# A hybrid attention / Fourier / recurrence step on one core: attention tables loaded in the first stage, queries turned backward per 128 tokens, the bias added in the bank

## The chip, the cores and the metric

The kernel runs on one core of a Trainium2 chip. The metric is the device time of one execution in microseconds. Three runs of the kernel before gave 1665.34, 1663.64 and 1665.82 us, median 1665.34. The profiled execution took 1663.64 us; its trace spans 1662.0 us.

## The reference

The kernel computes one step of a two-layer trunk, for 128 context tokens ("prompt") and 256 latent tokens ("sample", a grid of 4 rows by 64 columns), model width 1024, all in fp32. Each layer is a half SwiGLU, a mixer, a half SwiGLU; each sub-layer has an RMSNorm and a scale, a shift and a gate made from a conditioning vector by a large matrix (`ada_w`). The mixer of layer 0, the "even mixer", is what the change touches:

```
q, k, v, f = split(h @ w_in)                       # 8 heads of 64, and 512 Fourier channels
s_loc = q k^T / 8 + rpb[head, row offset, column offset]   # 16 columns around the query only
s_ctx = q cache_k^T / 8                            # 128 cached context keys
p = softmax([s_loc, s_ctx])
y = [p_loc v + p_ctx cache_v, real(fft2(f))] @ w_out
```

For prompt tokens the attention is plain, over the prompt's 128 keys. The mixer's outputs also include the prompt's keys and values as a new cache.

## The kernel before

The token axis T = 384 is in the free dimension, features are on the partitions. Six stages follow each other: ffn, mix0, ffn, ffn, mix1, ffn (`STAGES`). Every stage consumes its weights in chunks of up to 1 MB. SyncE loads chunk n into one of two buffers `w_raw` (L463) as soon as the low part of chunk n-2 is done (`load` waits for `s_lo`). ScalarE rounds it to a high part (`split_hi`, L636), VectorE subtracts to get the low part (`split_lo`, L993), and TensorE runs three products for each pair of tiles (`mm3`, L1547 to L1549). An ffn has 22 chunks of its first matrix (0 to 21 in the first stage) and then 16 half chunks of its second (22 to 37, 704 KB each, loaded by `load_w2`); mix0 has 8 chunks of `w_in` and 4 of `w_out`. VectorE also makes products for the modulation vectors out of `ada` tiles (`ada_half`, L1016), which GpSimd's queue loads in halves of 512 KB (L569, `load_pair`), each after the products of the half before. In the mixers TensorE makes those products itself (`ada_rows`, L1577) and the result passes through VectorE (`copy_rows`, L1035; `add_rows`, L997) and TensorE again (`ada_back`, L1586).

In the first ffn the queue order of VectorE for each tile of the first matrix is: low part two chunks ahead, SiLU product (L1208), low part of the hidden tile (L1219), the modulation products (for the last two tiles: after L1219). The first half chunk of the second matrix needs hidden tiles 0 to 10, the second half chunk needs all 22 (`s_gl`).

In mix0 the attention of 4 head pairs is cut into 24 units: (pair, what, head of the pair), where what 0 is the prompt and 1, 2 the two blocks of 128 sample queries. So 16 units have the table. A unit is in turn: scores on TensorE into bank 5 (L1855 local, L1858 bias, L1859 cached keys); maximum, negation on VectorE (L1291, L1292); exponential on ScalarE (L766); reciprocal and scaling on VectorE (L1294, L1295); turn by TensorE into bank 6 (L1867); copy to SBUF by ScalarE (L760); values on TensorE (L1882). The units are set among the k steps of the projections by hand (`MIX0_UNITS`): unit t puts the turn of unit t-1 and the scores of unit t between two steps.

The bias table `bias` (per head 128 x 6 x 64) is read straight from `na_rpb` by 16 DMAs with a window that runs backward over the queries, so row p of the table belongs to query 127-p. That is why L1858 multiplies it by an antidiagonal matrix `anti` while it accumulates into the bank. What lies outside the 16 columns is set to -1e30 by four GpSimd instructions (`window`, L593). `load_mix0` (L486 ff.) issues three loads (cached keys, cached values, Fourier tables, together 1.28 MB) and the 16 bias loads (96 KB each), after the wait for all of the first stage's products and after chunk 2 of mix0; GpSimd runs the windows after the second pair of `ada` loads in mix0.

Of the kernel before, what the change touches and what calls it, by code (L numbers as in the profile page):

```python
# [21 lines left out]
ALU = mybir.AluOpType  # L22
ACT = mybir.ActivationFunctionType
AX = mybir.AxisListType.X

P = 128
# [34 lines left out]
BW = P // COL_GROUPS  # L61
IN_BLOCK = 5
C_ID = 0
C_ANTI = C_ID + P
C_MEAN = C_ANTI + P
C_MEANH = C_MEAN + P
C_SEL = C_MEANH + P
C_ID32 = C_SEL + 2
# [8 lines left out]
def shape_constants():  # L77

    c = np.zeros((P, C_END), np.float64)
    c[:, C_ID:C_ID + P] = np.eye(P)  # L80
    c[:, C_ANTI:C_ANTI + P] = np.eye(P)[::-1]
    c[:, C_MEAN:C_MEAN + P] = 1.0 / D
    c[:, C_MEANH:C_MEANH + P] = 1.0 / P
    for j in range(COL_GROUPS):
        c[32 * j:32 * j + 2, C_SEL:C_SEL + 2] = np.eye(2)
    s = np.arange(P)[:, None]
    s, t = s % BW, np.arange(BW)[None, :]
    c[:, C_ID32:C_ID32 + BW] = s == t
    for lv in range(IN_BLOCK):
        w = 1 << lv  # L90
        c[:, C_MASK + lv * BW:C_MASK + (lv + 1) * BW] = (s // (2 * w) == t // (2 * w)) & (s // w != t // w)
    n = np.arange(P)
    ang = 2 * np.pi * ((n[:, None] * n[None, :]) % P) / P
    c[:, C_DG:C_DG + P] = np.cos(ang)
    c[:, C_DG + P:C_DG + 2 * P] = np.sin(ang)
    c[:, C_DT128:C_DT128 + P] = np.cos(ang) / np.sqrt(NP_ * P)
    c[:, C_DT128 + P:C_DT128 + 2 * P] = -np.sin(ang) / np.sqrt(NP_ * P)
    k = np.arange(NS_)
    for tt in range(2):
        a = 2 * np.pi * (((tt * P + n)[:, None] * k[None, :]) % NS_) / NS_  # L100
        at = C_DT256 + tt * 2 * NS_
        c[:, at:at + NS_] = np.cos(a) / np.sqrt(NS_ * P)
        c[:, at + NS_:at + 2 * NS_] = -np.sin(a) / np.sqrt(NS_ * P)
    return c.astype(np.float32)
# [37 lines left out]
def build(nc, x_prompt, x_sample, cache_k, cache_v, state_hgrn, c, c_ctx, ada_w, ada_b, norm_g,  # L142
# [5 lines left out]
    with ExitStack() as ctx:  # L148
# [33 lines left out]
        gg = sb("gg", [P, FT, 2, T], F32R)  # L182
        ident = cst[:, C_ID:C_ID + P]
        rb = ps[6]
        anti = cst[:, C_ANTI:C_ANTI + P]

        silu_a = [sb(f"silu_a{i}", [P, T]) for i in range(2)]
        g_raw = [sb(f"g_raw{i}", [P, T]) for i in range(2)]
# [12 lines left out]
        kT = at("kT", [P, 4, T])  # L201
        vtok = at("vtok", [P, TB, NAW])
        fT = at("fT", [P, 4, T])
        bias = at("bias", [P, HEADS, SLOTS, GRID_W])
        ck = at("ck", [P, NAW])
        ckT = at("ckT", [P, 4, P])
        cv = at("cv", [P, NAW])
        dft = at("dft", [P, C_END - C_DG])
        nk = at("nk", [P, NAW])
        prob = [at(f"prob{i}", [P, T]) for i in range(3)]  # L210
        probT = [at(f"probT{i}", [P, T]) for i in range(2)]
# [1 line left out]
        assert arena[0] + 2 * 24 * 4 <= SBUF_END  # L213
        ssum = at("ssum", [P, 24])
        srec = at("srec", [P, 24])
        ab = xf[:, :, :].rearrange("p k t -> p (k t)").rearrange("p (b g c) -> p b g c", b=TB, g=4)

        QUADS = 4
# [200 lines left out]
        def y_stage(tb):  # L419

            return w_raw[tb // 2][:, tb % 2 * D:(tb % 2 + 1) * D]

        def blk(ap, lv):
            return ap.rearrange("p (b two w) -> p b two w", two=2, w=1 << lv)

# [18 lines left out]
        def _(sp):  # L444
# [41 lines left out]
            def load_mix0():  # L486


                sp.wait_ge(s_used, BASE[1])
                sp.dma_start(ck[:, :], cache_k[0, 0].rearrange("t h d -> t (h d)")).then_inc(s_kv, 16)  # L490
                sp.dma_start(cv[:, :], cache_v[0, 0].rearrange("t h d -> t (h d)")).then_inc(s_kv, 16)
                sp.dma_start(dft[:, :], consts[:, C_DG:C_END]).then_inc(s_kv, 16)

                for half in range(2):
                    for head in range(HEADS):
                        row = head * RPB_R + ROWS + half
                        src = bass.AP(tensor=na_rpb.tensor, offset=row * RPB_C + WIN_C - 1 - (GRID_W - 1),
                                      ap=[[1, GRID_W], [RPB_C, SLOTS], [1, GRID_W]])  # L500
                        sp.dma_start(bias[half * GRID_W:(half + 1) * GRID_W, head, :, :], src).then_inc(s_rpb, 16)
# [12 lines left out]
            for s, (kind, layer, j) in enumerate(STAGES):  # L514
                n0 = BASE[s]
                if kind == "ffn":
                    w1, w2 = ffn_w1[layer, j // 2], ffn_w2[layer, j // 2]
                    first = 1 if s == 0 else 0
                    with sp.Fori(first, FT // 2) as i:
                        for slot in range(2):  # L520
                            load_w1(n0 + 2 * i + slot, slot, w1, (2 * i + slot) * P)
                    with sp.Fori(0, KT) as i:
                        for half in range(2):
                            load_w2(n0 + FT + 2 * i + half, half, w2, half, i * P)
                else:
# [5 lines left out]
                        cols = [part * D + pair * 256 for pair, part in HG_ORDER]  # L531
                    for i, col in enumerate(cols):
                        load_square(n0 + i, i % 2, w_in[0], col)
                        if kind == "mix0" and i == 2:
                            load_mix0()
                    for i in range(4):
                        load_square(n0 + n_in + i, i % 2, w_out[0], 256 * i)

# [15 lines left out]
        def _(pool):  # L554
# [40 lines left out]
                                        channel_multiplier=sign).then_inc(s_bias, 1)  # L595


            for i in range(n_pairs[1]):
                load_pair(pair_at[1] + i + 1, (pair_at[1] + i + 1) // per_layer, 1)
                if i == 1:  # L600
                    pool.wait_ge(s_rpb, 16 * 2 * HEADS)
                    for n_sel in range(4):
                        window(n_sel)
            def block_products(pair):
                b = pair % 2
                pool.wait_ge(s_dec, 2 * pair + 2)
# [24 lines left out]
        def _(act):  # L631
# [95 lines left out]
            def mix0(s):  # L727
                n0 = BASE[s]

                def copy_chunk(i):  # L730
# [9 lines left out]
                    elif part == 0:  # L740
                        for h2 in range(2):
                            rows = slice(HD * h2, HD * h2 + HD)
                            for e, b in enumerate((b0, b1)):
                                last = nc.scalar.activation(qz[rows, h2, 2 * half + e, :], b[rows, 0:T], ACT.Copy,
                                                            scale=HD ** -0.5)
                    else:
                        dst = (None, kT, None, fT)[part]
# [4 lines left out]
                def unit(t):  # L752

                    if 0 < t <= 24:
                        u = t - 1
                        width = NP_ if units[u][2] == 0 else T
                        act.wait_ge(s_tr, u + 1)
                        if u >= 2:
                            act.wait_ge(s_pv, u - 1)
                        nc.scalar.activation(probT[u % 2][:, 0:width], turned[:, 0:width], ACT.Copy).then_inc(s_pt, 1)  # L760
                    if t < 24:
                        width = NP_ if units[t][2] == 0 else T
                        act.wait_ge(s_mx, t + 1)
# [218 lines left out]
        def _(dve):  # L982
# [300 lines left out]
            def mix0(s):  # L1283
                n0 = BASE[s]

                def unit(t):

                    if t < 24:
                        width = NP_ if units[t][2] == 0 else T
                        dve.wait_ge(s_sc, t + 1)  # L1290
                        link(nc.vector.reduce_max(smax[:, t:t + 1], scored[:, 0:width], AX))  # L1291
                        nc.vector.tensor_scalar(smax[:, t:t + 1], smax[:, t:t + 1], -1.0, None, ALU.mult).then_inc(s_mx, 1)  # L1292
                        dve.wait_ge(s_exp, t + 1)
# [249 lines left out]
        def _(pe):  # L1543
# [297 lines left out]
            def mix0(s):  # L1841
                n0 = BASE[s]

                def scores(u):
# [7 lines left out]
                        return  # L1852
                    b = what - 1
                    q = qz[:, h2, pair, NP_ + b * P:NP_ + (b + 1) * P]
                    nc.tensor.matmul(scored[:, 0:NS_], q, kT[:, pair, NP_:T], start=True, stop=False)  # L1855

                    tab = bias[:, 2 * pair + h2, 2 - 2 * b:6 - 2 * b, :].rearrange("p r c -> p (r c)")
                    nc.tensor.matmul(scored[:, 0:NS_], anti, tab, start=False, stop=True)  # L1858
                    nc.tensor.matmul(scored[:, NS_:T], q, ckT[:, pair, :], start=True, stop=True).then_inc(s_sc, 1)  # L1859

                def turn(u):
# [86 lines left out]
                for i in range(2, 8):  # L1948

                    def between(k, i=i):  # L1950
# [4 lines left out]
                        if k in MIX0_UNITS[i]:  # L1955
                            if MIX0_UNITS[i][k] == 0:
                                pe.wait_ge(s_ckv, 1)
                                pe.wait_ge(s_qz, 2)
                                pe.wait_ge(s_bias, 4)
                            unit(MIX0_UNITS[i][k])  # L1960
                        if (i, k) == (6, 5):
                            turn_keys()
# [272 lines left out]
```

## Time and profile before

| | |
|---|---|
| median of 3 runs | 1665.34 us (1663.64 to 1665.82) |
| profiled execution | 1663.64 us, span 1662.0 us |
| first ffn, about 50 to 326 us | TensorE busy nearly throughout |
| mix0, about 326 to 515 us | TensorE 178.7 us busy of 189 |
| busy over the span | PE 97%, PEld 94%, DVE 67%, ACT 41%, POOL 9% |

PE is TensorE, PEld its weight loads, DVE VectorE, ACT ScalarE, POOL GpSimd, SPq the DMA queue of SyncE. TensorE's busy time counts pipelined instructions one over the other, so it says where it idled but not how near it is to its peak. The order in which to read it: which engine the chain that ended last runs through; then who TensorE waited for within the stage that changes; then, for each step that is moved, the rows of the place it goes to.

### The profile page before, as it was taken

What the parts mean: (1) busy time and instruction counts of PE and PEld (TensorE: products, weight loads), DVE (VectorE), ACT (ScalarE), POOL (GpSimd) and SP (SyncE); (2) the same over time, 40 slices, a digit from 0 to 9 for tenths busy, and PEclk for the clock granted to TensorE, in tenths of its full rate; (3) what the DMA queues carried; (4) which work ended last, traced back from release to release, by engine and by line L of the source; (5) the groups of instructions that cost most, each with busy time, mean ns of one, the idle gap of its engine ahead of it and who ended that gap; (6) DMA issues with size and microseconds to landing.
All of it is one profiled execution on the core that took longest, in us unless ns stands there. A gap on an engine that the chain in (4) does not pass through costs nothing.

```text
span 1662.0 us, 29412 instructions
## 1 busy us (share of the span) xinstructions
PE 1608.9 (97%) x11138; PEld 1557.3 (94%) x11138; DVE 1110.8 (67%) x1942; ACT 678.6 (41%) x913; POOL 144.9 (9%) x196
## 2 busy tenths in 40 slices
PE   5999999989999999999999999999999989999998
PEld 3999999978889999999999999989999889999997
DVE  4788876654546888866788886566677768743333
ACT  3444422434325434322544432266666534444223
POOL 0000000031010100000000000003122000000000
PEclk8999999999999999999999999999999999999999
DMA  9666656675334666556466655554232334544342
GB/s 315 177 189 177 189 161 169 197 202 191 126 101 139 194 188 182 173 159 171 126 196 182 188 166 173 170 172 156 92 114 84 109 102 139 164 127 126 105 124 88
DMA packets 349452, 261.88 MB, mean 158 GB/s; under 512 B 15305, under 2 KB 326978, under 8 KB 349378
## 3 DMA queue, kind: packets, MB, share of 16 engines
q1 hardware_dynamic: 326178, 191.09, 39.8%
q0 software_dynamic: 18432, 67.12, 12.7%
q10 hardware_dynamic: 4768, 2.62, 0.5%
q8 instruction: 54, 0.88, 0.2%
q14 instruction: 20, 0.16, 0.0%
HBM read 257.65 MB, written 3.15 MB: 157 GB/s over the span
## 4 chain that ended last, share of the span: by engine, by line
PE 88%; DVE 5%; ACT 2%; SPq 2%; issue 1%; DMA 1%; POOL 1%; DVEq 0%; POOLq 0%; ACTq 0%
PE bank L1547 25%; PE bank L1549 25%; PE bank L1548 24%; PE bank L1701 2%; PE bank L1565 1%; DVE w_lo L993 1%; PE bank L1577 1%; PE bank L1715 1%; PE bank L1716 1%; PE bank L1706 1%; SPq L508 1%; PE bank L1688 1%; POOL bias L593 1%; ACT w_hi L636 1%; DMA first_ada<-in_ada_w 1%
## 5 line engine op out<-in xcount | busy, mean ns | idle before, releaser
L993 DVE TENSOR_TENSOR w_lo<-w_raw,w_hi 128x2048 fp32r<-128x2048 f32 (+1 forms) x188 | 391.3, 2081 | 317.5 <-ACT w_hi L636 316.1
L1547 PE MATMUL bank<-xh,w_hi 128*128 128x384 f32 x1568 | 533.4, 340 | 4.6 <-DVE w_lo L993 3.4
L1549 PE MATMUL bank<-xh,w_lo 128*128 128x384 f32 x1568 | 524.6, 335 | 0.0
L1548 PE MATMUL bank<-xl,w_hi 128*128 128x384 f32 x1568 | 524.3, 334 | 0.0
L636 ACT ACTIVATE w_hi<-w_raw 128x2048 fp32r<-128x2048 f32 (+1 forms) x188 | 325.5, 1731 | 271.4 <-PE bank L1549 262.9
L1547 PEld LDWEIGHTS bank<-xh,w_hi 128*128 128x128 f32 x1568 | 294.4, 188 | 9.7 <-issue 7.1
L1548 PEld LDWEIGHTS bank<-xl,w_hi 128*128 128x128 f32 x1568 | 294.6, 188 | 0.4
L1549 PEld LDWEIGHTS bank<-xh,w_lo 128*128 128x128 f32 x1568 | 294.3, 188 | 0.0
L1016 DVE SCALAR_TENSOR_TENSOR acc<-ada,cond,acc 128x256 f32<-128x256 f32 x644 | 283.3, 481 | 9.8
L1547 PE MATMUL bank<-gg,w_hi 128*128 128x384 f32 x768 | 261.3, 340 | 0.0
L1549 PE MATMUL bank<-gg,w_lo 128*128 128x384 f32 x768 | 258.5, 337 | 0.0
L1548 PE MATMUL bank<-gg,w_hi 128*128 128x384 f32 x768 | 258.4, 336 | 0.0
L569 POOL DMA_DIRECT2D ada<-in_ada_w x128 | 96.0, 751 | 1185.9 <-DVE acc L1016 916.3
L698 ACT ACTIVATE gg<-g_raw 128x384 f32 (+1 forms) x88 | 46.3, 526 | 254.2 <-DVE g_raw L1208 254.2
L1547 PEld LDWEIGHTS bank<-gg,w_hi 128*128 128x128 f32 x768 | 144.2, 188 | 1.8 <-issue 1.8
L1548 PEld LDWEIGHTS bank<-gg,w_hi 128*128 128x128 f32 x768 | 144.3, 188 | 0.0
L1549 PEld LDWEIGHTS bank<-gg,w_lo 128*128 128x128 f32 x768 | 144.1, 188 | 0.0
L695 ACT ACTIVATE silu_a<-bank 128x384 f32<-128x384 f32 x88 | 43.3, 492 | 192.0 <-PE bank L1549 176.6
L1219 DVE TENSOR_TENSOR gg<-g_raw,gg 128x384 f32 (+1 forms) x88 | 48.7, 553 | 15.2 <-ACT gg L698 15.2
L695 ACT ACT_TABLE_LOAD x40 | 51.3, 1283 | 0.7
L682 ACT ACTIVATE xh<-xf,prm 128x128 fp32r<-128x128 f32 x96 | 37.8, 447 | 27.9 <-DVE xf L1129 13.9
L1208 DVE TENSOR_TENSOR g_raw<-silu_a,bank 128x384 f32<-128x384 f32 x88 | 48.1, 547 | 0.0
(203 smaller groups left out, 1622.1 us busy)
## 6 DMA issues: line engine op xcount, KB each, us to landing
w_raw<-in_ffn_w SPq DMA_DIRECT2D x176, 512.0 KB, 5.0
ada<-in_ada_w POOLq DMA_DIRECT2D x128, 512.0 KB, 4.0
w_raw<-in_mix_w_in SPq DMA_DIRECT2D x56, 512.0 KB, 4.6
w_raw<-in_ffn_w SPq DMA_DIRECT2D x64, 384.0 KB, 3.7
w_raw<-in_ffn_w SPq DMA_DIRECT2D x64, 320.0 KB, 4.1
first_ada<-in_ada_w SPq DMA_DIRECT2D x8, 1024.0 KB, 12.7
w_raw<-in_mix_w_out SPq DMA_DIRECT2D x16, 512.0 KB, 4.6
bias<-in_na_rpb SPq DMA_DIRECT2D x16, 96.0 KB, 7.2
```

What stands on the lines that cost most here:

```text
L569: pool.dma_start(ada[half][:, :, :], src[:, half * 4:half * 4 + 4, bass.ds(col, 256)]).then_inc(s_adaw[half], 16)
L636: nc.scalar.activation(w_hi[slot][:, 0:size], w_raw[slot][:, 0:size], ACT.Copy).then_inc(s_hi, 1)
L682: last = nc.scalar.activation(xh[:, k, a:b], xf[:, k, a:b], ACT.Identity, bias=prm[:, prm_tile(m, 0) + k, cnd:cnd + 1])
L695: nc.scalar.activation(silu_a[slot][:, :], ps[2 * slot][:, 0:T], ACT.Silu).then_inc(s_sa, 1)
L698: nc.scalar.activation(gg[:, bass.ds(cc, 1), 0, :].rearrange("p a t -> p (a t)"), g_raw[slot][:, :], ACT.Copy).then_inc(s_gh, 1)
L993: nc.vector.tensor_tensor(w_lo[slot][:, 0:size], w_raw[slot][:, 0:size], w_hi[slot][:, 0:size].bitcast(F32), ALU.subtract).then_inc(s_lo, 1)
L1016: ins = nc.vector.scalar_tensor_tensor(acc[:, cnd, :], ada[half][:, k, :], scalar, acc[:, cnd, :], ALU.mult, ALU.add)
L1208: nc.vector.tensor_tensor(g_raw[slot][:, :], silu_a[slot][:, :], ps[2 * slot + 1][:, 0:T], ALU.mult).then_inc(s_gm, 1)
L1219: nc.vector.tensor_tensor(gg[:, bass.ds(cc, 1), 1, :].rearrange("p a t -> p (a t)"), g_raw[slot][:, :], gg[:, bass.ds(cc, 1), 0, :].rearra ...
L1547: nc.tensor.matmul(out, ah, bh, start=first, stop=False)
L1548: nc.tensor.matmul(out, ah, bl, start=False, stop=False)
L1549: return nc.tensor.matmul(out, al, bh, start=False, stop=last)
```

## The change

`load_mix0` is issued in the first ffn, between the last load of the first matrix (chunk 21) and the first of the second (chunk 22), and no longer waits for the stage's end; the tables get places in SBUF of their own. The four windows run on GpSimd right after the first stage's `ada` loads. The queries are written backward within each 128 tokens (ScalarE writes with a step of -1), so that scores stand in the table's order; the antidiagonal matrix and L1858 are gone, VectorE adds the table to the bank ahead of the maximum, and the turned probabilities are written backward, which restores the order. The first of these additions waits for the windows; TensorE no longer does.

```
@@ constants: C_ANTI and its 128 columns of consts are gone
-        C_ANTI = C_ID + P
-        anti = cst[:, C_ANTI:C_ANTI + P]
@@ SBUF: bias, ck, cv, dft no longer among the mixer's other tiles
+        arena[0] = max(arena[0], nc.sbuf_base)
+        bias = at("bias", [P, HEADS, SLOTS, GRID_W])
+        ck = at("ck", [P, NAW])
+        cv = at("cv", [P, NAW])
+        dft = at("dft", [P, C_END - C_DG])
@@
+        def backward(ap):
+            blocks = ap.rearrange("p (b q) -> p b q", q=P)
+            return bass.AP(tensor=blocks.tensor, offset=blocks.offset + P - 1,
+                           ap=[blocks.ap[0], blocks.ap[1], [-1, P]])
@@ SyncE
             def load_mix0():
-                sp.wait_ge(s_used, BASE[1])
                 sp.dma_start(ck[:, :], ...
@@
                             load_w1(n0 + 2 * i + slot, slot, w1, (2 * i + slot) * P)
+                    if s == 0:
+                        load_mix0()
                     with sp.Fori(0, KT) as i:
@@
-                        if kind == "mix0" and i == 2:
-                            load_mix0()
@@ GpSimd
+            pool.wait_ge(s_rpb, 16 * 2 * HEADS)
+            for n_sel in range(4):
+                window(n_sel)
             for i in range(n_pairs[1]):
                 load_pair(pair_at[1] + i + 1, (pair_at[1] + i + 1) // per_layer, 1)
-                if i == 1:
-                    pool.wait_ge(s_rpb, 16 * 2 * HEADS)
-                    for n_sel in range(4):
-                        window(n_sel)
@@ ScalarE
-  last = nc.scalar.activation(qz[rows, h2, 2 * half + e, :], b[rows, 0:T], ACT.Copy, scale=HD ** -0.5)
+  last = nc.scalar.activation(backward(qz[rows, h2, 2 * half + e, :]),
+                              b[rows, 0:T].rearrange("p (b q) -> p b q", q=P), ACT.Copy, scale=HD ** -0.5)
@@
-  nc.scalar.activation(probT[u % 2][:, 0:width], turned[:, 0:width], ACT.Copy).then_inc(s_pt, 1)
+  nc.scalar.activation(backward(probT[u % 2][:, 0:width]),
+                       turned[:, 0:width].rearrange("p (b q) -> p b q", q=P), ACT.Copy).then_inc(s_pt, 1)
@@ VectorE, unit(t)
+                        if units[t][2]:
+                            pair, h2, what = units[t]
+                            if t == 2:
+                                dve.wait_ge(s_bias, 4)
+                            tab = bias[:, 2 * pair + h2, 4 - 2 * what:8 - 2 * what, :].rearrange("p r c -> p (r c)")
+                            link(nc.vector.tensor_tensor(scored[:, 0:NS_], scored[:, 0:NS_], tab, ALU.add))
@@ TensorE, scores(u)
-                    nc.tensor.matmul(scored[:, 0:NS_], q, kT[:, pair, NP_:T], start=True, stop=False)
-                    tab = bias[:, 2 * pair + h2, 2 - 2 * b:6 - 2 * b, :].rearrange("p r c -> p (r c)")
-                    nc.tensor.matmul(scored[:, 0:NS_], anti, tab, start=False, stop=True)
+                    nc.tensor.matmul(scored[:, 0:NS_], q, kT[:, pair, NP_:T], start=True, stop=True)
@@
-                                pe.wait_ge(s_bias, 4)
```

## Rows read from the trace of the kernel before

**Rows 1.** The page's chain that ended last: share of the span by engine and line.
```profile
PE 88%; DVE 5%; ACT 2%; SPq 2%; issue 1%; DMA 1%; POOL 1%; DVEq 0%; POOLq 0%; ACTq 0%
```
**Rows 2.** Waits of TensorE, 325 to 515 us: who for whom, total us, times, longest.
```profile
PE bank L1547 <- DVE w_lo L993: 2.2, 1, 2.2
PE bank L1850 <- POOL bias L593: 1.5, 1, 1.5
PE bank L1867 <- DVE prob L1295: 1.4, 2, 1.0
```
**Rows 3.** SyncE's timeline, 200 to 520 us: start, length, what, count.
```profile
310.97 13.91 SPq L463 DMA_DIRECT2D w_raw<-in_mix_w_in  x6
...
326.74 20.56 SPq L501 DMA_DIRECT2D bias<-in_na_rpb  x16
347.34 41.11 SPq L463 DMA_DIRECT2D w_raw<-in_mix_w_in  x10
```
**Rows 4.** ScalarE's timeline at chunk 3 of mix0; in brackets idle time and releaser.
```profile
356.14 1.91 ACT L636 ACTIVATE w_hi<-w_raw 128x2048 fp32r<-128x2048 f32 x1 [6.74 <-DMA w_raw<-in_mix_w_in]
```
**Rows 5.** The chain in order of time, 320 to 405 us: start, length, piece.
```profile
376.21 0.43 PE bank L1858 x2
```
**Rows 6.** VectorE's timeline in mix0: a low part, two scalings of probabilities.
```profile
358.09 3.55 DVE L993 TENSOR_TENSOR w_lo<-w_raw,w_hi 128x2048 fp32r<-128x2048 f32 x1 [5.08 <-ACT w_hi L636]
...
444.64 0.42 DVE L1295 TENSOR_SCALAR prob<-prob,srec 128x384 f32<-128x384 f32 x1
...
462.17 0.42 DVE L1295 TENSOR_SCALAR prob<-prob,srec 128x384 f32<-128x384 f32 x1
```
**Rows 7.** TensorE's timeline: two turns of probabilities.
```profile
445.12 0.55 PE L1867 MATMUL bank<-cst,prob 128*128 128x128 f32 x3 [0.33 <-DVE prob L1295]
...
465.09 0.55 PE L1867 MATMUL bank<-cst,prob 128*128 128x128 f32 x3
```
**Rows 8.** DMA queues, 342 to 346 us: packets, MB, share of 16 engines.
```profile
q1 hardware_dynamic: 1737, 0.43, 70.5%
```
**Rows 9.** SyncE's timeline, 195 to 215 us: loads of chunks 21 and 22.
```profile
202.29 9.27 SPq L463 DMA_DIRECT2D w_raw<-in_ffn_w  x4
```
**Rows 10.** ScalarE's timeline, 222 to 232 us.
```profile
223.31 1.38 ACT L636 ACTIVATE w_hi<-w_raw 128x1408 fp32r<-128x1408 f32 x1
...
231.70 0.49 ACT L695 ACTIVATE silu_a<-bank 128x384 f32<-128x384 f32 x1 [4.33 <-PE bank L1549]
```
**Rows 11.** VectorE's timeline, 200 to 265 us.
```profile
224.72 1.63 DVE L993 TENSOR_TENSOR w_lo<-w_raw,w_hi 128x1408 fp32r<-128x1408 f32 x1 [1.02 <-ACT w_hi L636]
...
233.49 1.62 DVE L993 TENSOR_TENSOR w_lo<-w_raw,w_hi 128x1408 fp32r<-128x1408 f32 x1 [1.45 <-ACT w_hi L636]
...
236.17 0.56 DVE L1219 TENSOR_TENSOR gg<-g_raw,gg 128x384 fp32r<-128x384 f32 x1 [0.59 <-ACT gg L698]
```
**Rows 12.** GpSimd's timeline, 180 to 350 us: loads of `ada` halves.
```profile
223.87 0.75 POOL L569 DMA_DIRECT2D ada<-in_ada_w  x1 [7.20 <-DVE acc L1016]
...
309.97 0.75 POOL L569 DMA_DIRECT2D ada<-in_ada_w  x1 [10.31 <-DVE acc L1016]
```
**Rows 13.** VectorE's timeline, 296 to 328 us: the end of the first ffn.
```profile
314.95 1.63 DVE L993 TENSOR_TENSOR w_lo<-w_raw,w_hi 128x1408 fp32r<-128x1408 f32 x1 [4.00 <-ACT w_hi L636]
...
318.02 3.52 DVE L1090 TENSOR_TENSOR xf<-xf 128x384 f32<-128x384 f32 x6
321.64 2.29 DVE L993 TENSOR_TENSOR w_lo<-w_raw,w_hi 128x2048 fp32r<-128x2048 f32 x1
325.41 0.74 DVE L1189 SCALAR_TENSOR_TENSOR x<-bank,hgate,x 128x128 f32<-128x128 f32 x2 [1.48 <-PE bank L1549]
```
**Rows 14.** Groups by shape, 326 to 515 us: count, busy us, mean ns, idle.
```profile
L760 ACT ACTIVATE probT<-bank 128x384 f32<-128x384 f32 x16 | 7.9, 491 | 23.4 <-PE bank L1867 23.4
```
**Rows 15.** The windows by their line: count, ns min/median/max, first and last start.
```profile
L593 POOL TENSOR_SCALAR_AFFINE_SELECT bias<-bias x4: 2445/2456/4387, 354.5 to 364.1; 64x2304 f32<-64x2304 f32 x4
```
**Rows 16.** Busy time by stretch: length, busy us (count) per engine, granted clock, DMA share, GB/s.
```profile
515.00:520.00 5.00, 3.54 (x12) 3.27 (x13) 3.47 (x11) 3.84 (x8) 0.00 (x0) 0.50 0.00 0
```

More of the change, by code:

```diff
@@ L63 @@
 C_ID = 0
-C_ANTI = C_ID + P
-C_MEAN = C_ANTI + P
+C_MEAN = C_ID + P
 C_MEANH = C_MEAN + P
@@ L80, in shape_constants @@
     c[:, C_ID:C_ID + P] = np.eye(P)
-    c[:, C_ANTI:C_ANTI + P] = np.eye(P)[::-1]
     c[:, C_MEAN:C_MEAN + P] = 1.0 / D
@@ L203, in build @@
         fT = at("fT", [P, 4, T])
-        bias = at("bias", [P, HEADS, SLOTS, GRID_W])
-        ck = at("ck", [P, NAW])
         ckT = at("ckT", [P, 4, P])
-        cv = at("cv", [P, NAW])
-        dft = at("dft", [P, C_END - C_DG])
         nk = at("nk", [P, NAW])
@@ L215, in build @@
         srec = at("srec", [P, 24])
+        arena[0] = max(arena[0], nc.sbuf_base)
[3 more added lines that the diff above has]
+        dft = at("dft", [P, C_END - C_DG])
+        assert arena[0] <= SBUF_END
         ab = xf[:, :, :].rearrange("p k t -> p (k t)").rearrange("p (b g c) -> p b g c", b=TB, g=4)
@@ L743, in copy_chunk @@
                             for e, b in enumerate((b0, b1)):
-                                last = nc.scalar.activation(qz[rows, h2, 2 * half + e, :], b[rows, 0:T], ACT.Copy,
+                                last = nc.scalar.activation(backward(qz[rows, h2, 2 * half + e, :]),
+                                                            b[rows, 0:T].rearrange("p (b q) -> p b q", q=P), ACT.Copy,
                                                             scale=HD ** -0.5)
```

## The prediction

> **What bounds the kernel now.** Read first the chain of waits by engine [rows 1]: 88% of it is TensorE. A change pays only where TensorE waits, where it has an instruction less, or, in the wrong direction, where something moved makes it wait in a stage that was full. So the second view is who TensorE waited for in mix0 [rows 2]: 2.2 us for the low part of a weight chunk, 1.5 us for the windows, 1.4 us for scaled probabilities. The first has its cause on the queue of SyncE: the loads of chunk 2 end at 324.88, the tables follow, and only at 347.34 is the queue free for chunk 3 [rows 3], which ScalarE awaits for 6.74 us, until 356.14 [rows 4]. Third come the rows of the place that the loads move to, the turn from the first to the second matrix of the first ffn, where TensorE never pauses and the question is how much slack the chunks have.
>
> **Gain in mix0, waits.** Without the table loads chunk 3 is asked for some 5 us earlier, its low part no longer holds TensorE (2.2), and the first unit waits for no windows (1.5): 3.7 us [rows 2]. I bound it by 3.2 and 4.2: waits of some 0.3 us for modulation rows sit just behind and may grow or go.
>
> **Gain in mix0, the bias product.** Each of the 16 units with a table loses a product that holds TensorE for 0.43 us [rows 5]: 16 x 0.43 = 6.9 us at most. In its place VectorE adds 128x256 in the bank, plus one link. No row shows an addition that writes a bank; the nearest are six linked additions of 128x384 in 3.52 us, 0.59 each [rows 13], by length 0.39 each. I take 0.46 and keep 0.39 and, for the unseen bank write, 0.9. The addition lies in the chain scores, maximum, exponential, scaling, turn. A unit keeps its 0.43 only if its turn comes later than the scaling by more than the addition. Unit 16's scaling starts at 444.64 and takes 0.42 [rows 6], its turn at 445.12 had waited 0.33 [rows 7]: here the addition cancels what is saved. Unit 20's scaling ends at 462.59 [rows 6], its turn comes at 465.09 [rows 7]: all is kept. Walking the 16 units so, with VectorE's other work in its order, I find units 2, 4, 5, 9, 20, 21 and 22 keep all (3.0 us), units 8, 11 and 14 a part (0.4 together), and units 3, 10, 15, 16, 17 and 23 nothing or slightly less (-0.1); 3 and 10 because VectorE goes from the scaling to a 2.3 us low part that TensorE or the next unit awaits. Sum 3.3 us, with ends 6.9 (nothing late) and, at an addition of 0.9, -2.
>
> **The backward writes.** Eight of queries, 24 of probabilities, on ScalarE. The trace has no step of -1. A 128x384 copy takes 0.491 [rows 14]; its mate, the exponential of the next unit, comes over 1 us later, so up to twice that is hidden by the wait for the maximum. I take 0, with ends 0 and +1 us. The page "SBUF — State Buffer" of the Trainium skill (section "Door 1: The DMA port swizzle") says that accesses within one 16-byte line go at full bandwidth; a backward walk stays in its line, so by the page too it would cost nothing, and no row here shows it.
>
> **Cost in the first ffn, the queue of SyncE.** Chunk 21 is asked for at 202.29, two DMAs that take 0.9 to issue, and chunk 22 some 8 us later, when the low part of chunk 20 is ready (these are the four loads of [rows 9]). Now 19 DMAs stand between. Their place before is almost the same picture: the two DMAs of a 1 MB chunk end at 324.88, the tables follow, the next chunk is asked for at 347.34 [rows 3] and landed at 356.14 [rows 4], 31.3 us after the first was issued. Put at 203.2 this lands chunk 22 at 234.5; less 0.9 because it has 704 KB, plus 1.5 because three `ada` halves are loaded there, every 8 to 9 us (the last of the three at 223.87 [rows 12]), where two ran before: 235.1. A count by bytes gives less: 2.4 MB of chunk and wide tables in the 7.9 us they took before, the first `ada` half 1.5, then 16 x 64 x 6 = 6144 packets of 256 B at 1737 per 4 us [rows 8], 14.2 us, with 1 us of start and two `ada` halves 3, and chunk 22 in 3.5 to 4: 233.3 to 233.9. I take 234. Ends: 229.8 (no `ada` slows the tables) and 235.5.
>
> Then the order of the engines. Chunk 22 landed lets its high part start, which was at 223.31 [rows 10], and its low part end 3.04 us later, at 226.35 [rows 11]; so it now ends at 237.0. TensorE came to chunk 22 at 231.5 (its last product of chunk 21 frees ScalarE at 231.70 [rows 10]) and idles 5.5 us. But VectorE's queue was held too: behind this low part stand two hidden tiles, 4 us of modulation products and the low part of chunk 23. From the end of the low part (226.35) to where the next could start (233.49 less 1.45 of waiting) are 5.69 us, and from that start to the last hidden tile (236.17 + 0.56) 3.24 [rows 11], together 8.93. The second half chunk needs that tile, so TensorE starts chunk 23 at 237.0 + 8.9 = 245.9, where it did at 237.2. **The stall is 8.8 us** (chunk 22's own part 5.5, then 3.3 more). Ends: 4.6 and 10.4. Later chunks have VectorE's 5.5 us or so inside their 33 products (5.7 us), as before.
>
> Here a page of the Trainium skill speaks the other way. "DMA: Bandwidth & Descriptors" (section "Why small descriptors are slow (HBM only)") gives a 256-byte descriptor 11 cycles where 8 move data. By that the 1.57 MB of the bias table would take some 6 us at the 0.35 MB per us of wide transfers, chunk 22 would land 9 us earlier, and the stall would vanish. The row above disagrees: 0.43 MB in 4 us. I go by the row; what comes of the rule is the first rival.
>
> **Cost at the end of the first ffn.** After the `ada` load at 309.97 [rows 12] GpSimd runs four windows of 2.45 us. In mix0 a window and a low part met: the low part took 3.55 [rows 6] where one alone takes 2.29 [rows 13], and the longest window 4.39 [rows 15], as if each waited for the other whole. The Trainium skill's page "SBUF — State Buffer" (section "Who interferes with whom") says so of VectorE instructions with two SBUF inputs; by the page those that read a bank go free. From 310.8 the windows end at 313.3, 315.9, then the low part of 314.95 waits 0.9 and holds the third window to 319.85; the sums of squares, due at 318.02, start about 319.95, let the fourth in (to 322.55 or so) and end at 325.8; the low part behind them ends at 328.1; the last residual, at 325.41 [rows 13], comes at 328.1: **2.7 us**, since all that follows (norm, first products) hangs on it. Ends 0 (waits fall into the 1.48 us of idle or the fourth window waits) and 3.5.
>
> **Clock.** Where TensorE idled most of 515 to 520 us the granted clock was 0.50, the lower level of 1.2 GHz [rows 16]. A 5.5 us idle may do the same; but a slower chunk 22 only fills the 3.3 us of waiting behind it. I take +0.6, ends 0 and 2.5. The constants' smaller first load: -0.2, ends -0.3 and 0.
>
> **The sum.** 1663.64 - 3.7 - 3.3 + 8.8 + 2.7 + 0.6 - 0.2 = 1668.5. The profiled execution is 1.7 under the median of the runs shown; on the median the same +4.9 gives **1670**.
>
> **The rivals.** (1) The tables fit into the first ffn: they stream faster with nothing else on the queues, stall 1 or less, windows hidden: 1665.3 - 3.7 - 3.3 + 1 = 1659 to 1661, faster. It decides at the landing of chunk 22: at 225 or before there is no stall. For it: half the DMA time of that stretch is idle, and the move takes 20 us of queue off a stage that waited for it. Against: the issue of 16 DMAs took 20.56 us [rows 3] and their packets were not short of engines (70%, [rows 8]), so idle engines don't help. (2) The stall comes, but the windows cost nothing, VectorE having slack: 1667. Against it stands the exclusive pair of rows above. (3) The chain of the units loses: an addition of 0.9 us or slow backward writes, so that units lose 2 instead of gaining 3.3, or the clock adds: 1676. For it: VectorE is in the chain in six units already. (4) The change doesn't do what it says for the product: TensorE's 0.43 are free but all late; that is the end at 0 inside these.
>
> **How the numbers follow.** Forecast 0.48 (own range 1667 to 1674), rival 1 0.19, rival 2 0.20, rival 3 0.13. A measurement of this kernel can tell some 0.2%, 3.3 us: faster is below 1662.0, slower above 1668.7. Slower: 0.43 + 0.02 + 0.12 = 0.57; same: 0.05 + 0.02 + 0.18 + 0.01 = 0.26; faster 0.17. The range, 1662 to 1676, leaves out most of rival 1 and the end of rival 3.
>
> **What would show it.** In the changed profile: the 19 issues on SyncE between about 203 and 225; ScalarE waiting for a load ahead of the high part of a 1408 chunk, until about 234; two TensorE gaps, about 5.5 and 3.3 us, near 231 and 243; chunk 24 and later at their old pace. At the end of that ffn, low parts and sums of squares stretched beside windows, and a residual later than TensorE's last product by more than before. In mix0 no gap ahead of chunk 3 or the first score, the stage shorter by 7 us, more turns with a wait of 0.2 to 0.4 for L1295, and a copy L760 of about 0.49. I am wrong in the first place if the 1408 high part starts by 225, in the second if the windows' times are 2.45 and the residual is on time, in the third if the addition takes over 0.6.

## The result, and the profile after

The changed kernel takes 1672.08 us (median of 17 runs, 1668.67 to 1678.65) against 1665.82 us (17 runs beside them, 1662.73 to 1673.63). The ratio is **1.0037, 95% interval 1.0025 to 1.0049**: slower by 6 us. Forecast were 1670, a range of 1662 to 1676, and "slower" as the likeliest of the three. The profiled execution has a span of 1668.1 us, 6.1 more than before.

The chain of the changed kernel by engine, to be laid beside [rows 1]: TensorE gives up four points, two of them to VectorE and one each to SyncE's queue and to ScalarE.

```profile
PE 84%; DVE 7%; SPq 3%; ACT 3%; issue 2%; DMA 1%; ACTq 0%; DVEq 0%; POOL 0%
```

Where the time went is read best at fixed marks that both kernels have, from VectorE's and ScalarE's timelines: the last low part of a whole chunk in the first ffn (216.93 before), the low part of its last half chunk (314.95 in [rows 13]), its last residual (325.41 there), the first query copy of mix0 (342.99), and the first square root of the next norm (514.30). Between them lie the chunks around the moved loads, the end of the first ffn, the norm with the first products of mix0, and mix0. The table was worked out from those rows, for the kernels below too; it gives the difference to before in us.

```
                     ahead   chunks   end of ffn   norm    mix0     sum
after                 -0.2      7.9          2.0    3.2    -7.2     5.6
e1 units only          1.1      0.4          0.2    0.0    -2.2    -0.5
e2 windows back        6.1      8.2          0.2    0.0    -1.4    13.2
e3 moves only          0.7      8.3          2.0    1.5    -4.1     8.4
e4 norm kept busy      0.3      8.3          2.0    2.0    -7.5     5.1
e5 tables spread       5.8      0.4          1.9    1.6    -7.7     2.1
e6 half the tables     0.5      1.4          1.9    3.2    -7.2    -0.2
e7 both spread         0.4     -0.0         -0.0    1.3    -7.3    -5.6
e8 moves spread        0.8     -0.0          0.0    0.0    -4.5    -3.7
```

The column "ahead" lies before any edit acts, but for the smaller load of constants. The other columns have their scatter too: one profile stands for each kernel, and e1, which moves nothing in the first ffn, shows 0.4 and 0.2 there. The profiled executions of e2 and e5 happened to come there some 6 us late, so those two are compared by their other columns and by their medians.

**The tables on SyncE's queue.** The timeline of SyncE, 195 to 260 us (start, length, what, count). The 16 table loads hold the queue for 18 us, and only behind them is the next chunk asked for:

```profile
202.05 1.00 SPq L469 DMA_DIRECT2D w_raw<-in_ffn_w  x2
203.26 1.06 SPq L495 DMA_DIRECT2D ck<-in_cache_k  x1
...
205.31 18.00 SPq L506 DMA_DIRECT2D bias<-in_na_rpb  x16
223.66 32.04 SPq L469 DMA_DIRECT2D w_raw<-in_ffn_w  x12
```

ScalarE's high part of chunk 22, in brackets the idle time before it and what ended it. The load landed at 233.2, where the high part had run at 223.31 [rows 10]:

```profile
233.22 1.38 ACT L640 ACTIVATE w_hi<-w_raw 128x1408 fp32r<-128x1408 f32 x1 [10.05 <-DMA w_raw<-in_ffn_w]
```

VectorE from there, to be laid beside [rows 11]: the low part of chunk 22, that of chunk 23 and the last hidden tile.

```profile
234.63 1.62 DVE L999 TENSOR_TENSOR w_lo<-w_raw,w_hi 128x1408 fp32r<-128x1408 f32 x1 [11.17 <-ACT w_hi L640]
...
241.87 1.62 DVE L999 TENSOR_TENSOR w_lo<-w_raw,w_hi 128x1408 fp32r<-128x1408 f32 x1
...
244.55 0.56 DVE L1225 TENSOR_TENSOR gg<-g_raw,gg 128x384 fp32r<-128x384 f32 x1 [0.59 <-ACT gg L702]
```

Who TensorE waited for, 190 to 340 us (us in total, times, longest). Two waits for data in this place, 4.9 and 0.9, though 7.9 us are lost:

```profile
PE bank L1559 <- DVE w_lo L999: 4.9, 1, 4.9
PE bank L1653 <- ACT xf L656: 2.4, 1, 2.4
PE bank L1559 <- DVE gg L1225: 0.9, 1, 0.9
```

The rest stands in the stretches: length, busy us (count) of TensorE, its weight loads, VectorE, ScalarE and GpSimd, granted clock, DMA share, GB/s. After the idle one the granted clock was 0.51, the lower level of 1.2 GHz, and TensorE did 15 products in 5 us, where it did 31 just before the idle:

```profile
226.00:231.00 5.00, 5.00 (x31) 5.00 (x30) 0.00 (x0) 0.00 (x0) 0.00 (x0) 1.00 0.93 255
231.00:236.00 5.00, 0.42 (x3) 0.10 (x1) 1.37 (x1) 1.38 (x1) 0.00 (x0) 0.81 0.62 158
236.00:241.00 5.00, 4.69 (x15) 4.69 (x16) 4.31 (x11) 2.17 (x3) 0.00 (x0) 0.51 0.53 145
```

**The windows at the end of the ffn.** GpSimd's timeline, and the windows by their line (count, ns min/median/max), against 2445 to 4387 in [rows 15]:

```profile
318.49 11.71 POOL L598 TENSOR_SCALAR_AFFINE_SELECT bias<-bias 64x2304 f32<-64x2304 f32 x4
```

```profile
L598 POOL TENSOR_SCALAR_AFFINE_SELECT bias<-bias x4: 2445/2596/3719, 318.5 to 327.5; 64x2304 f32<-64x2304 f32 x4
```

VectorE's timeline beside them. The six linked sums take 5.63 us where they took 3.52 [rows 13], and the residual that all that follows hangs on comes 12.46 behind the low part, not 10.46:

```profile
322.63 2.38 DVE L999 TENSOR_TENSOR w_lo<-w_raw,w_hi 128x1408 fp32r<-128x1408 f32 x1 [4.00 <-ACT w_hi L640]
...
327.34 5.63 DVE L1096 TENSOR_TENSOR xf<-xf 128x384 f32<-128x384 f32 x6
332.89 2.29 DVE L999 TENSOR_TENSOR w_lo<-w_raw,w_hi 128x2048 fp32r<-128x2048 f32 x1
335.09 0.74 DVE L1195 SCALAR_TENSOR_TENSOR x<-bank,hgate,x 128x128 f32<-128x128 f32 x2
```

**The norm.** The stretches from the wait for that residual on. The idle one is followed by two at the lower level, and there the first products of mix0 run:

```profile
332.00:337.00 5.00, 2.52 (x17) 2.15 (x15) 3.80 (x5) 0.72 (x2) 0.00 (x0) 0.95 0.13 31
337.00:342.00 5.00, 4.12 (x26) 2.53 (x25) 1.03 (x4) 2.52 (x4) 1.52 (x2) 0.50 0.62 197
342.00:347.00 5.00, 4.41 (x15) 4.45 (x16) 5.00 (x16) 3.53 (x9) 0.00 (x0) 0.53 0.54 192
```

**mix0.** TensorE's waits, 325 to 525 us, beside [rows 2]. The 2.2 for a low part and the 1.5 for the windows are gone; the waits for scaled probabilities have grown from 1.4 in 2 to 3.7 in 6:

```profile
PE bank L1876 <- DVE prob L1307: 3.7, 6, 1.2
PE bank L1589 <- DVE prm L1003: 1.8, 3, 1.4
```

The groups by shape (count, busy us, mean ns, idle): the addition in the bank, and the turned probabilities written backward, 491 ns before [rows 14]:

```profile
L1302 DVE TENSOR_TENSOR bank<-bank,bias 128x256 f32<-128x256 f32 x16 | 6.9, 431 | 15.8 <-PE bank L1868 15.8
L765 ACT ACTIVATE probT<-bank 128x384 f32<-128x384 f32 x16 | 7.8, 490 | 19.8 <-PE bank L1876 19.8
```

### The profile page after: what moved, and what is told of

Its sections match the earlier page's. It is cut to its first block, busy times and chain, and to the rows that moved or that the text cites. A ratio compares the mean times of both kernels' runs of the same rounds, so it can differ in the third digit from the quotient of the medians.

```text
span 1668.1 us, 29364 instructions
## 1 busy us (share of the span) xinstructions
PE 1606.9 (96%) x11106; PEld 1555.2 (93%) x11106; DVE 1119.3 (67%) x1958; ACT 677.7 (41%) x913; POOL 144.6 (9%) x196
## 4 chain that ended last, share of the span: by engine, by line
PE 84%; DVE 7%; SPq 3%; ACT 3%; issue 2%; DMA 1%; ACTq 0%; DVEq 0%; POOL 0%
PE bank L1559 24%; PE bank L1561 23%; PE bank L1560 23%; DVE w_lo L999 2%; PE bank L1713 2%; PE bank L1577 1%; ACT w_hi L640 1%; SPq L506 1%; PE bank L1589 1%; PE bank L1718 1%; SPq L513 1%; PE bank L1700 1%; PE bank L1728 1%; PE bank L1727 1%; SPq L469 1%
```

## The experiments

Diffs are against the changed kernel. Ratios are to the kernel before, timed beside each: its median was 1667.62 us beside e1 to e4, and 1666.82 us beside e5 to e8.

### e1: the units changed, loads and windows in their old place

```
                 def load_mix0():
+                sp.wait_ge(s_used, BASE[1])
...
-                    if s == 0:
-                        load_mix0()
...
+                        if kind == "mix0" and i == 2:
+                            load_mix0()
...
                 load_pair(pair_at[1] + i + 1, (pair_at[1] + i + 1) // per_layer, 1)
+                if i == 1:
+                    pool.wait_ge(s_rpb, 16 * 2 * HEADS)
+                    for n_sel in range(4):
+                        window(n_sel)
```

> The changed units alone (queries and probabilities backward, table added in the bank), with the table loads and the windows back in mix0 where they were. My theory: the loss of the whole change comes from the two moves, and the units gain by themselves, 3.0 us by the trace after (16 x 0.43 us of TensorE, less what the added 0.43 us of VectorE gives back where a turn waits for the scaling), and another 1 to 1.5 us, since the first unit no longer waits for the windows on TensorE and the first addition comes some 10 us later: 4 to 4.5 us faster than before. Rival: the units gain nothing, the addition only takes the place of the product in the chain, and all of what mix0 gained came from the moves: within 1 us of before.

Measured: 1665.13 us, ratio 0.9988 (0.9972 to 1.0003), which is not clear of no change at all; the parts are read from the rows. The three columns between "ahead" and mix0 are within 0.4 of before, so all of the loss there belongs to the moves. But mix0 gained 2.2 us only, half of what was expected. TensorE's waits in mix0 say why, with a releaser that cost 0.3 before:

```profile
PE bank L1591 <- DMA ada<-in_ada_w: 4.6, 2, 3.8
```

GpSimd's timeline before, then in e1, with the windows and the modulation weights in one queue:

```profile
354.45 12.10 POOL L593 TENSOR_SCALAR_AFFINE_SELECT bias<-bias 64x2304 f32<-64x2304 f32 x4
366.50 1.51 POOL L569 DMA_DIRECT2D ada<-in_ada_w  x2
```

```profile
356.18 12.03 POOL L599 TENSOR_SCALAR_AFFINE_SELECT bias<-bias 64x2304 f32<-64x2304 f32 x4
368.16 1.52 POOL L575 DMA_DIRECT2D ada<-in_ada_w  x2
```

The two loads behind the windows can't be issued before 368.16, and TensorE reaches the products that want them earlier than before: neither the windows (1.5) nor the low part of chunk 3 (2.2) holds it on the way. The wait for the windows has moved to VectorE; the low part came in time because, in this profile, the 16 tables left SyncE's queue after 17.7 us and not after 20.6, which no edit of e1 explains. So the 3.7 us of those two waits came back as 4.6 at the products. Behind it the granted clock was 0.72 from 372 to 378 us, where it was 1.00 before.

### e2: the change, with only the windows back in mix0

The diff is the last part of that of e1.

> The whole change, but the four windows run again after the second pair of loads in mix0. My theory: the table loads alone cost 7.9 us in the first ffn (low part 22 about 10 us late, then the hidden tile), while at the end of that ffn the residual is on time, and the clock stays at 2.4 GHz there: the 2.0 us of shared waiting and 3.2 us of slow clock go, 5.2 us in all; mix0 pays at most 1.5 us for a low part beside a window and a later load of modulation weights. Against before: +7.9 - 7.2 + 1 = +1 to +2.5 us, 4 to 5 faster than the change. Rival (the windows cost nothing, the idle there comes from something else that moved, such as the later loads): the same as the change, +6.

Measured: 1674.91 us, ratio 1.0037 (1.0022 to 1.0052). A miss: 4 to 5 us less than the change were expected. The end of the ffn and the norm cost 0.2 and 0.0 us here, against 2.0 and 3.2 in the change: with the windows gone the residual is in time and the clock stays up. But mix0 gains only 1.4 where the change gains 7.2, and by the ratio nothing is won over the change. VectorE's timeline at the end of the ffn, undisturbed as in [rows 13]; then who TensorE waits for in mix0; then GpSimd's timeline:

```profile
332.35 3.52 DVE L1097 TENSOR_TENSOR xf<-xf 128x384 f32<-128x384 f32 x6
...
339.96 0.74 DVE L1196 SCALAR_TENSOR_TENSOR x<-bank,hgate,x 128x128 f32<-128x128 f32 x2 [1.58 <-PE bank L1562]
```

```profile
PE bank L1590 <- DMA ada<-in_ada_w: 4.7, 2, 2.6
```

```profile
369.02 10.78 POOL L598 TENSOR_SCALAR_AFFINE_SELECT bias<-bias 64x2304 f32<-64x2304 f32 x4
379.75 1.51 POOL L574 DMA_DIRECT2D ada<-in_ada_w  x2
```

And the stretch behind that wait, at a granted clock of 0.58:

```profile
384.00:390.00 6.00, 3.87 (x25) 2.57 (x24) 1.21 (x5) 0.73 (x3) 1.49 (x2) 0.58 0.68 217
```

So the windows have a price in either place. In mix0 it had been covered by the waits of 2.2 and 1.5 us, which are gone here. Of the nearly 6 us that mix0 gains less than in the change, 4.1 stand as a longer wait for `ada` (4.7 against 0.6); the slow stretch behind it is the likely rest, not taken apart.

### e3: the moves alone, units of before

```
+    c[:, C_ANTI:C_ANTI + P] = np.eye(P)[::-1]
...
-                        if units[t][2]:
...
-                            link(nc.vector.tensor_tensor(scored[:, 0:NS_], scored[:, 0:NS_], tab, ALU.add))
...
+                    tab = bias[:, 2 * pair + h2, 2 - 2 * b:6 - 2 * b, :].rearrange("p r c -> p (r c)")
+                    nc.tensor.matmul(scored[:, 0:NS_], anti, tab, start=False, stop=True)
```

The two backward writes of ScalarE are plain ones again.

> The two moves alone, with the units of before (antidiagonal product, forward writes). If the parts add up: +7.9 stall, +5.2 at the end of the first ffn, -4.1 of waits in mix0: +9 us against before. If the units are what costs time in mix0, this kernel is faster than the changed one.

Measured: 1673.94 us, ratio 1.0041 (1.0026 to 1.0057). The stall is there again (8.3 us), and so is the late residual (2.0), but the norm lost 1.5 us where 3.2 had been put; by the marks the sum is 8.4 us, by the ratio 6.8, against the 9 expected. mix0 gains 4.1 us, by the waits alone; the change gains 7.2, so the new units are worth 3.1. TensorE's waits, 200 to 525 us: the one at chunk 22, and in mix0 those for probabilities, at their 1.4 of before:

```profile
PE bank L1548 <- DVE w_lo L994: 5.2, 1, 5.2
...
PE bank L1868 <- DVE prob L1296: 1.4, 2, 1.1
```

### e4: the change, with nine idle products in the norm

```
                 mean_part(m, 0)
+                if m == 1:
+                    busy(ps[0], 5)
                 mean_part(m, KT - 1)
+                if m == 1:
+                    busy(ps[0], 2)
...
+            def busy(bank, n):
+
+                for _ in range(n):
+                    nc.tensor.matmul(bank[:, 0:T], ident, cst[:, 0:T], start=True, stop=True)
```

Two more stand behind the spreading of the norm's result. The nine products are read by nobody.

> The whole change, and in the norm between the first ffn and mix0 nine products 128x128x384 of constants into a bank that nobody reads, in three places where TensorE waits (5 ahead of the second mean, 2 ahead of the modulation products, 2 behind the spread). They add nothing to the result. If the 3.2 us between the late residual (+2.0 over the shift) and the first low products (+5.2 over it) are the clock, and it falls because TensorE stood idle, then the granted clock stays at 1.00 there and the kernel is 2 to 3 us faster than the change. If the clock falls anyway (it looks at what came before, or the filling is too thin) it is within 1 us of the change or slower by the products. If those 3.2 us were not the clock but ScalarE or VectorE, the same.

Measured: 1670.55 us, ratio 1.0023 (1.001 to 1.0036). The stretches that were at 0.50 and 0.53 in the change:

```profile
337.00:342.00 5.00, 5.00 (x37) 3.19 (x36) 0.19 (x1) 2.24 (x3) 0.56 (x1) 1.00 0.65 210
342.00:347.00 5.00, 4.83 (x24) 3.98 (x24) 4.99 (x16) 3.50 (x9) 0.97 (x2) 1.00 0.67 205
```

The clock stayed at its upper level, 2.4 GHz, and the norm lost 2.0 us, not 3.2. These 2.0 are there by the first product of mix0 (343.43, so 7.4 us behind the residual, where it was 5.4 before) and don't grow after it. At a full clock the likeliest cause is the fillers themselves: the first five take 3.47 us and stand in front of the second mean. So the fillers cost about what they give back. e3 and e5, without them, lost only 1.5 and 1.6 us in the norm, and by its time this kernel is 0.14% or 2.3 us faster than the change, with intervals that overlap: that the fillers gain anything is not shown. What e4 shows is that the 3.2 us of the change go with the lower clock: in the stretches where TensorE was kept busy the clock did not fall.

### e5: tables in pairs behind chunks 24 to 31, windows as in the change

```
+                        for i in range(KT):
+                            for half in range(2):
+                                load_w2(n0 + FT + 2 * i + half, half, w2, half, i * P)
+                                for b in range(2):
+                                    at_ = 0 + 2 * (2 * i - 2 + half) + b
+                                    if i and at_ < 2 * HEADS:
+                                        load_table(at_)
```

`load_table` issues one of the 16 loads; the block of 16 is taken out of `load_mix0`.

> The whole change, but the 16 table loads are issued in pairs behind each of the chunks 24 to 31 of the first ffn, not in a block ahead of chunk 22 (the three wide loads stay there); windows as in the change. My theory: the queue of SyncE in front of chunk 22 is the stall, each pair costs a later chunk 1.8 us of queue where it has some 6 us: chunk 22 lands in time, the stall of 7.9 us and the slow clock behind it are gone, what stays is the cost of the windows at the end of that ffn (2.0 late residual, up to 3.2 of clock): 7 to 8 us faster than the change, 1 to 2 us faster than before. Rival (the small transfers slow every chunk wherever they run, since their packets share the engines): the stall is only spread, at most 3 us faster than the change.

Measured: 1663.65 us, ratio 0.9985 (0.9973 to 0.9997). The stall is gone (0.4 us, as in e1, which moves no loads), although the three wide loads still stand ahead of chunk 22: the 16 small ones were the cause. The high part of chunk 22 (start less the 5.8 us of "ahead": 223.4, as before) waits for no load, and a pair of tables takes 1.38 us on SyncE's queue (the three after it 1.28 to 2.60):

```profile
229.16 1.38 ACT L651 ACTIVATE w_hi<-w_raw 128x1408 fp32r<-128x1408 f32 x1
```

```profile
233.22 1.38 SPq L507 DMA_DIRECT2D bias<-in_na_rpb  x2
```

The late residual stays, with 5.63 for the six sums. The same 16 loads cost 7.5 us more as a block than in pairs (7.9 less 0.4); by the ratios 0.52% or 8.7 us.

### e6: eight tables ahead of chunk 22, eight in pairs

As e5, with `range(8)` as the block and 8 in place of 0 in `at_`.

> Half the dose: 8 of the table loads in a block ahead of chunk 22, the other 8 in pairs behind chunks 24 to 27. A table load took 18.0 / 16 = 1.1 us of queue, so chunk 22 should land 9 us earlier than in the change, at about 224.5 against the 225.3 from which a delay begins. My theory: no or under 1 us of stall, so within 1 us of the kernel with all of them in pairs. If the cost were in proportion to the number of loads and not in what exceeds the slack, half the stall, 4 us, is left.

Measured: 1663.67 us, ratio 0.9988 (0.9976 to 0.9999). Chunk 22 landed at 227.0, 3.7 later than it was used before (0.5 of it stand in the column "ahead"), and 1.4 us are lost:

```profile
206.26 10.30 SPq L507 DMA_DIRECT2D bias<-in_na_rpb  x8
```

```profile
227.01 1.38 ACT L651 ACTIVATE w_hi<-w_raw 128x1408 fp32r<-128x1408 f32 x1 [3.11 <-DMA w_raw<-in_ffn_w]
```

Here a load took 1.29 us of queue, more than the 1.1 that I had put, and chunk 22 came 6.2 us earlier than in the change, not 9: hence the 1.4 us where under 1 was expected. By its time this kernel can't be told from e5. With eight loads 1.4 us and with sixteen 7.9: there is slack first, and then each load costs, as the working by the landing of chunk 22 had it.

### e7: tables in pairs, windows one by one behind modulation loads

As e5, and on GpSimd:

```
-            for n_sel in range(4):
-                window(n_sel)
...
+            with pool.Fori(pair_at[0] + 1, last - 1) as p:
+                load_pair(p, 0, 0)
             pool.wait_ge(s_rpb, 16 * 2 * HEADS)
+            load_pair(last - 1, 0, 0, ((), (0,)))
+            load_pair(last, 0, 0, ((1,), (2, 3)))
```

The last argument names the windows that follow the one and the other half's load.

> The loads in pairs as in the kernel above, and the windows one behind each of the last three halves of modulation weights in the first ffn (two behind the last), so that no two stand beside the sums of squares at its end. My theory: no stall, no late residual (the last window ends 0.2 to 1 us ahead of the sums), clock at 2.4 GHz, all of mix0's gain: against before -7 us, -12 to -13 against the change. If the windows' cost comes with any place in the first ffn (VectorE short of time there), 2 or more us of it are left. If the clock at the start of mix0 is chance, its 3.2 us stay.

Measured: 1659.57 us, **ratio 0.9959 (0.9946 to 0.9971)**. It beats both kernels, before by 7 us and the changed one by 0.78% or 13 us. GpSimd's timeline shows the windows 11 to 12 us apart, and VectorE's the end of the ffn as it was in [rows 13]:

```profile
287.56 2.80 POOL L583 TENSOR_SCALAR_AFFINE_SELECT bias<-bias 64x2304 f32<-64x2304 f32 x1
...
299.75 2.76 POOL L583 TENSOR_SCALAR_AFFINE_SELECT bias<-bias 64x2304 f32<-64x2304 f32 x1
...
310.86 5.40 POOL L583 TENSOR_SCALAR_AFFINE_SELECT bias<-bias 64x2304 f32<-64x2304 f32 x2
```

```profile
315.36 2.37 DVE L1014 TENSOR_TENSOR w_lo<-w_raw,w_hi 128x1408 fp32r<-128x1408 f32 x1 [4.00 <-ACT w_hi L655]
...
319.18 3.52 DVE L1111 TENSOR_TENSOR xf<-xf 128x384 f32<-128x384 f32 x6
...
325.82 0.74 DVE L1210 SCALAR_TENSOR_TENSOR x<-bank,hgate,x 128x128 f32<-128x128 f32 x2 [0.92 <-PE bank L1576]
```

The last two windows still stretch one low part (2.37, alone 1.63), and it costs nothing: 4 us of idle stand before it. e7 both separates the windows and sets them earlier, clear of the sums; which of the two does it was not taken apart.

One part of the forecast failed: the clock. The norm lost 1.3 us with its residual on time. The same stretch of the norm in e7, then in e8, where nothing was lost:

```profile
327.00:332.00 5.00, 4.01 (x28) 2.60 (x28) 1.08 (x4) 2.58 (x5) 1.52 (x2) 0.66 0.57 184
```

```profile
327.00:332.00 5.00, 3.13 (x31) 2.38 (x32) 2.05 (x7) 3.75 (x7) 1.52 (x2) 1.00 0.69 222
```

### e8: the moves of e7, units of before

The moves of e7 with the edits of e3.

> The same two placings (loads in pairs, windows singly) with the units of before: antidiagonal product, forward writes. My theory: the moves done so give mix0's waits back, 3.7 to 4.2 us faster than before, and the units add 3 us to that in the kernel above. If the units gain only through what the moves take away (their first addition), this kernel is as fast as the one above.

Measured: 1661.58 us, ratio 0.9974 (0.9962 to 0.9985). The moves alone, well placed, give 4 us. Between e7 and e8 lie the units alone: 2.0 us by the medians, 0.15% or 2.5 us by the ratios, 2.8 us in mix0. The intervals of the two ratios overlap a little, so the rows in mix0, where e3 and the change differ by 3.1 in the same way, are the better evidence.

## Why the prediction was right, point by point

- **Landing of chunk 22**: 234 predicted, 233.2 measured. The count by bytes (233.3 to 233.9) was the nearer of the two ways. The row of [rows 8] held against the rule of the Trainium skill, "DMA: Bandwidth & Descriptors", section "Why small descriptors are slow (HBM only)": in the changed kernel 16 loads took 18 us of queue, where that rule had made some 6 of them, and rival 1, which needed a landing by 225, is out.
- **Stall**: 8.8 predicted, 7.9 measured, 8.3 in e3; gone in e5. From the end of the low part to the last hidden tile 8.86 us passed (8.93 predicted). The picture of two gaps was half right. The first, 5.5 predicted, was 4.9. The second, predicted at 3.3, shows as 0.9, because chunk 22 ran at the lower clock: its products started 0.32 us apart until 240.9, where 0.17 is the full pace, and some 14 of them filled 2.1 us. As the prediction said, a slower chunk 22 costs nothing of its own.
- **End of the ffn**: 2.7 predicted, 2.0 measured. The order was as told (low part held, sums stretched, next low part late, residual late); that the windows are the cause is shown by e2 and e7, where windows elsewhere give 0.2 and 0.0. The longest window was 3.72 us, so the pair waited less than by its whole length each time. The trace (a low part 2.38 against 1.63, six sums 5.63 against 3.52) agrees with the Trainium skill, "SBUF — State Buffer", section "Who interferes with whom", where VectorE instructions with two SBUF inputs and GpSimd instructions that read SBUF get in each other's way.
- **Clock: the term that was mis-sized**: 0.6 predicted, 3.2 measured in the norm in this profile. The prediction looked for the clock at chunk 22, and the dear place was the norm, where a residual 2.0 late was followed by two stretches at 0.50 and 0.53. The row that it went by was itself one of a norm: 515 to 520 us before is the norm behind mix0. It was also misread, TensorE being busy for 3.54 of those 5 us and not idle for most of them [rows 16]. So the trace of before already showed a norm with a lower clock, and the sum had no such term. Of the runs with the late residual all four without fillers lost 1.5 to 3.2 us there (change, e3, e5, e6). Of those without it, before, e1, e2 and e8 lost none, at a granted clock of 1.00 throughout; e7 lost 1.3 with no late residual, so a part is chance, and one profile each can't split it. That each loss is one of the clock is shown; that the late residual brings it down is likely and not shown. The end given was 2.5; 3.2 lies beyond it.
- **Waits in mix0**: -3.7 predicted; -4.1 in e3.
- **Units**: -3.3 predicted; -3.1 (change less e3), -2.8 (e7 less e8). Full price would have been 6.9. Of the 3.8 not gained, 2.3 stand as longer waits for probabilities (1.4 to 3.7, the longest 1.2 where 0.2 to 0.4 was predicted); the other 1.5, and which of the 16 units lost, were not followed. Addition 0.431 us (0.46 with its link, 0.9 was the upper end); backward copies 490 ns against 491: rival 3's first half is out.
- **Constants**: -0.2, and -0.2 at the first mark, which is inside what chance does there.
- **Sum**: by the same order 7.9 + 2.0 + 3.2 - 7.2 - 0.2 makes 5.6 before rounding, against 4.9 predicted. What the marks leave, 0.5 to the span and 0.6 to the medians, is inside the scatter. The way, the places and the two costs of the moves were right by their mechanism. That the sum came so near was in part luck: the stall was put 0.9 too high, the end of the ffn 0.7 too high and the clock 2.6 too low, and these largely cancel.

Two expectations behind the prediction failed for one reason. I priced the windows by what they do to VectorE, and not by what stands behind them on GpSimd. In the changed kernel the loads behind them wait for the norm anyway; in mix0 they do not (e1, e2). The chain of before couldn't show it, as earlier waits covered it; its timeline could: the `ada` pair at 366.50 behind the 12.10 us of windows (shown under e1).

## What to carry to other kernels

Work that is moved off a stage that waits is paid in the stage that receives it, and here the price hung on how and where it was laid, not on its sum: 16 loads in one block ahead of a chunk cost 7.9 us and in pairs behind later chunks 0.4; four windows in one block beside the sums made a residual 2.0 us late, and apart and earlier they did not. Size of piece and place were changed together in both, so which counts for more is open; e6 shows only that a block of half the size cost much less than half. So cut what is moved into pieces, and lay each where its queue has idle time behind it, ahead of nothing that is due. And when a wait is removed, look which later ones on the same queue it had covered.

## What the hardware showed that I had not expected

- A load of 96 KB in packets of 256 B held SyncE's queue for 1.13 us in a block of 16 (18.00 / 16), for 1.29 in a block of 8 and in the pairs of e5 for 0.64 to 1.30 (the first four took 1.38, 1.28, 1.71 and 2.60). The first pair behind e6's block took 3.43. That issue is cheap while few are under way fits these numbers; no run tests it by itself.
- The lower clock comes after short idles, too, but not each time. In the changed kernel TensorE was busy for 2.52 of 5 us, and the next ten were at 0.50 to 0.53; with nine products that nobody reads it stayed at 1.00 (e4). With the same norm on time it fell in e7 and stayed up in before, e1, e2 and e8.
- A write at a step of -1 by ScalarE cost nothing: 490 ns against 491 for 128x384. An addition in place in a bank, 128x256, took 431 ns.
